# A DiT trunk's first modulation: 24 weight chunks split into high and low halves on ScalarE and GpSimd and multiplied in fp32r

### Which function is being tuned?

```python
def adaln(cond, w_ada, b_ada):
    mod = jax.nn.silu(cond) @ w_ada + b_ada
    return jnp.split(mod, N_MOD, axis=-1)

def modulate(h, shift, scale):
    return h * (1.0 + scale) + shift

sh1, sc1, g1, sh2, sc2, g2 = [m[:, None, :] for m in adaln(c, w_ada[i], b_ada[i])]
hl = modulate(rmsnorm(xl), sh1, sc1)
csh1, csc1, cg1, csh2, csc2, cg2 = adaln(c_ctx, w_ada[i], b_ada[i])
hc = modulate(rmsnorm(xc), csh1, csc1)
yl = hl @ w_qkv          # and v of the context from hc @ w_qkv
```

### What does the change do?

In groups 0 to 2 the SH chunks of the next quarter are no longer multiplied in native fp32. ACT copies each chunk to fp32r (`start_hi`, two slots), Pool subtracts to get `start_lo` (in place of the chunk in its ring of four), and PE multiplies both by `cond_r`, 128 x 4 per tile: the high and low halves of the two conditions. So a chunk takes four fp32r matmuls of 512 columns instead of two native fp32 ones, and the result has four rows, which DVE adds in two steps. Pool's loads into `early_ring` stand in one order with its subtractions. The SC chunks get two slots instead of four, because `start_hi` takes the place of two. The first quarter's chunks stay in native fp32.

```diff
+        start_lo = at("start_lo", [P, 4, 2, ADA_COLS], F32R, at_u + 48 * KB)
+        start_hi = at("start_hi", [P, 2, 2, ADA_COLS], F32R, at_u + 88 * KB)
+        cond_r = at("cond_r", [P, KT, 4], F32R, at_ada + 6 * KB)
...
         def sums_slot(n):
-            return first_x[:, 6 + n % 4, :, :] if n % 4 < 2 else first_c[:, 4 + n % 4, :, :]
+            return first_x[:, 6 + n % 2, :, :]
...
-                sp.wait_ge(start_step, 32 if n < 4 else 32 + 4 * (n - 3))
-                sp.dma_start(sums_slot(n), ada_rows(q, SC1 * P + g * ADA_COLS)).then_inc(sums_full[n % 4], 16)
+                sp.wait_ge(start_step, 32 if n < 2 else 32 + 4 * (n - 1))
+                sp.dma_start(sums_slot(n), ada_rows(q, SC1 * P + g * ADA_COLS)).then_inc(sums_full[n % 2], 16)
...
+            def early_chunk(j, q):
+
+                wait(pool, ada_step, 16 * j + 2 * q - 2)
+                pool.dma_start(early_ring[:, q % 2, :, :],
+                               ada_w[0][:, 2 * q:2 * q + 2, (ADA_FIRST + j) * ADA_COLS:(ADA_FIRST + j + 1) * ADA_COLS]
+                               ).then_inc(early_full[q % 2], 16)
+
+            def split_lo(n):
+
+                pool.wait_ge(start_hi_made, n + 1)
+                nc.gpsimd.tensor_tensor(start_lo[:, n % 4, :, :], start_ring[:, n % 4, :, :], start_hi[:, n % 2, :, :], ALU.subtract
+                                        ).then_inc(start_lo_made, 1)
+
             pool.wait_ge(first_used, 8)
-            for j in range(ADA_WIDE[0]):
+            for g in range(3):
                 for q in range(8):
-
-                    wait(pool, ada_step, 16 * j + 2 * q - 2)
-                    pool.dma_start(early_ring[:, q % 2, :, :],
-                                   ada_w[0][:, 2 * q:2 * q + 2, (ADA_FIRST + j) * ADA_COLS:(ADA_FIRST + j + 1) * ADA_COLS]
-                                   ).then_inc(early_full[q % 2], 16)
+                    if g < ADA_WIDE[0] and q < 2:
+                        early_chunk(g, q)
+                    split_lo(8 * g + q)
+                    if g < ADA_WIDE[0] and q >= 2:
+                        early_chunk(g, q)
...
+            def split_hi(n):
+
+                se.wait_ge(start_full[n % 4], 16 * (n // 4 + 1))
+
+                wait(se, start_used, n - 1)
+                nc.scalar.activation(start_hi[:, n % 2, :, :], start_ring[:, n % 4, :, :], ACT.Copy).then_inc(start_hi_made, 1)
...
+            split_at = (0, 0, 2, 2, 3, 4, 5, 5)
...
+                    if g < 3:
+                        for q in range(8):
+                            if split_at[q] == u:
+                                split_hi(8 * g + q)
...
-                add_mod(SH1 + 4 * g, ps[:, 7, 8:16].rearrange("p (k c) -> p c k", c=2))
+                if g == 0:
+                    add_mod(SH1, ps[:, 7, 8:16].rearrange("p (k c) -> p c k", c=2))
+                for h in range(2 if g > 0 else 0):
+                    if h == 1:
+                        ve.wait_ge(mod_made, 3 * g + 1)
+                    add_mod(SH1 + 4 * g, ps[:, 7, 8:24].rearrange("p (k h c) -> p h c k", h=2, c=2)[:, h, :, :])
...
-                pe.wait_ge(start_full[n % 4], 16 * (n // 4 + 1))
-                multiply(n % 8, start_ring[:, n % 4, :, :]).then_inc(start_used, 1)
+                if n == 0:
+                    pe.wait_ge(cond_split, 2)
+                pe.wait_ge(start_lo_made, n + 1)
+                for t in range(2):
+                    k = 2 * (n % 8) + t
+                    mm(ps[0:4, 6, :], cond_r[:, k, 0:4], start_hi[:, n % 2, t, :], start=(k == 0), stop=False)
+                    last = mm(ps[0:4, 6, :], cond_r[:, k, 0:4], start_lo[:, n % 4, t, :], start=False, stop=(k == 15))
+                last.then_inc(start_used, 1)
```

More of the change, by code:

```diff
@@ L195, in program @@
         broad_sum = at("broad_sum", [P, D], F32, at_u + 80 * KB)
-        mod_rows = at("mod_rows", [2, ADA_COLS], F32, at_ada + 4 * KB)
+        mod_rows = at("mod_rows", [4, ADA_COLS], F32, at_ada + 4 * KB)
         start_sum = at("start_sum", [P, 2, ADA_COLS], F32, at_ada)
@@ L278, in program @@
         start_used = sem("start_used")
-        sums_full = [sem(f"sums_full{n}") for n in range(4)]
+        start_hi_made, start_lo_made, cond_split = sem("start_hi_made"), sem("start_lo_made"), sem("cond_split")
+        sums_full = [sem(f"sums_full{n}") for n in range(2)]
         start_step, start_reduced = sem("start_step"), sem("start_reduced")
@@ L587, in copy_rows @@
                 wait(se, mod_turned, g)
-                nc.scalar.activation(mod_rows[:, :], ps[0:2, 6, :], ACT.Copy).then_inc(mod_copied, 1)
+                n = 2 if g == 0 else 4
+                nc.scalar.activation(mod_rows[0:n, :], ps[0:n, 6, :], ACT.Copy).then_inc(mod_copied, 1)
+            def split_hi(n):
+                se.wait_ge(start_full[n % 4], 16 * (n // 4 + 1))
+                wait(se, start_used, n - 1)
+                nc.scalar.activation(start_hi[:, n % 2, :, :], start_ring[:, n % 4, :, :], ACT.Copy).then_inc(start_hi_made, 1)
             def modulate(g, m):
-                se.wait_ge(mod_made, 2 * g + 2)
+                se.wait_ge(mod_made, 3 * g + 2)
                 xn, dst, table = ((xn_l, xs, vec), (xn_c, cs, ctx_mod))[m]
@@ L624, in keep_v @@
                                      ).then_inc(v_kept, 1)
+            nc.scalar.activation(cond_r[:, :, 0:2], cond[:, :, :].rearrange("p c k -> p k c"), ACT.Copy).then_inc(cond_split, 1)
+            split_at = (0, 0, 2, 2, 3, 4, 5, 5)
             for g in range(4):
@@ L1084, in start_chunk @@
                 else:
-                    ve.wait_ge(sums_full[n % 4], 16 * (n // 4 + 1))
+                    ve.wait_ge(sums_full[n % 2], 16 * (n // 2 + 1))
                     rows = sums_slot(n)
@@ L1128, in _ @@
             low_h(0, 1)
+            ve.wait_ge(cond_split, 1)
+            nc.vector.tensor_tensor(cond_r[:, :, 2:4], cond[:, :, :].rearrange("p c k -> p k c"), cond_r[:, :, 0:2], ALU.subtract).then_inc(cond_split, 1)
             def add_v(n):
@@ L1742, in multiply_next @@
                     pe.wait_ge(mod_copied, n // 8 + 1)
-                pe.wait_ge(start_full[n % 4], 16 * (n // 4 + 1))
-                multiply(n % 8, start_ring[:, n % 4, :, :]).then_inc(start_used, 1)
+                if n == 0:
[6 more added lines that the diff above has]
+                last.then_inc(start_used, 1)
             def make_mods(g):
                 pe.wait_ge(mod_copied, g + 1)
-                wait(pe, mod_made, 2 * g)
+                wait(pe, mod_made, 3 * g - 1)
+                n = 2 if g == 0 else 4
                 for t in range(4):
-                    last = nc.tensor.transpose(ps[:, 7, 8 + 2 * t:10 + 2 * t], mod_rows[:, P * t:P * t + P], ident[0:2, 0:2])
+                    last = nc.tensor.transpose(ps[:, 7, 8 + n * t:8 + n * t + n], mod_rows[0:n, P * t:P * t + P], ident[0:n, 0:n])
                 last.then_inc(mod_turned, 1)
```

### Where does the old version spend its time?

The page is one execution under the profiler, slowest core; times in us unless marked ns, Lnnn a source line. Parts: engine busy times, 40 slices in busy tenths (PEclk is TensorE's granted clock), DMA queues, the critical chain, the costliest instruction groups (busy, mean ns, idle before and its releaser), DMA issues.

```text
span 2649.2 us, 39816 instructions
## 1 busy us (share of the span) xinstructions
PE 2580.8 (97%) x14346; PEld 2184.2 (82%) x14346; DVE 2050.6 (77%) x2711; ACT 1282.9 (48%) x1727; POOL 197.9 (7%) x301
## 2 busy tenths in 40 slices
PE   5999999998999999999999999999999999999998
PEld 3666788876888888888888888888888888888887
DVE  5676988676788888997888799879888877675543
ACT  4322133467655555555444454445555555554443
POOL 1000222000000000110111001101000000000000
PEclk8999999999999999999999999999999999999999
DMA  8764888434567777887889779977688866665553
GB/s 312 274 231 164 295 279 275 141 104 143 167 207 252 262 264 240 285 279 227 278 292 291 247 267 334 326 249 267 212 273 267 266 192 191 189 190 183 186 183 131
DMA packets 464926, 623.53 MB, mean 235 GB/s; under 512 B 18772, under 2 KB 404214, under 8 KB 457616
## 3 DMA queue, kind: packets, MB, share of 16 engines
q1 hardware_dynamic: 424256, 450.94, 51.3%
q0 software_dynamic: 40208, 170.51, 19.7%
q10 hardware_dynamic: 320, 0.13, 0.0%
HBM read 619.41 MB, written 2.10 MB: 235 GB/s over the span
## 4 chain that ended last, share of the span: by engine, by line
PE 85%; DVE 8%; ACT 3%; issue 2%; DMA 2%; SPq 0%; ACTq 0%; POOL 0%; DVEq 0%
PE ps L1878 45%; PE ps L1880 23%; PE ps L1868 5%; PE ps L1869 2%; PE ps L1730 2%; DVE w_lo L1103 2%; PE ps L1786 2%; PE ps L1787 2%; PE ps L1788 2%; DMA raw<-in_sconv_w_in_dram 1%; ACT w_hi L607 1%; DMA first_x<-in_w_ada_dram 1%; DVE ada_sum L1164 1%; ACT rot L656 1%; DVE xm L1330 0%
## 5 line engine op out<-in xcount | busy, mean ns | idle before, releaser
L607 ACT ACTIVATE w_hi<-raw 128x1024 fp32r<-128x1024 f32 (+1 forms) x800 | 829.9, 1040 | 806.2 <-PE ps L1880 495.2
L1103 DVE TENSOR_TENSOR w_lo<-raw,w_hi 128x1024 fp32r<-128x1024 f32 (+1 forms) x800 | 956.3, 1201 | 328.0 <-ACT w_hi L607 325.1
L1878 PE MATMUL ps<-xs,w_hi 128*128 128x512 f32 x2944 | 1038.7, 398 | 2.8 <-DVE w_lo L1103 2.8
L1880 PE MATMUL ps<-xs,w_lo 128*128 128x256 f32 x2944 | 822.1, 279 | 0.0
L1878 PEld LDWEIGHTS ps<-xs,w_hi 128*128 128x128 f32 x2944 | 552.5, 188 | 135.7 <-issue 6.6
L1880 PEld LDWEIGHTS ps<-xs,w_lo 128*128 128x128 f32 x2944 | 555.2, 189 | 3.3 <-issue 3.1
L1878 PE MATMUL ps<-act,w_hi 128*128 128x512 f32 x1408 | 497.6, 398 | 0.0
L1880 PE MATMUL ps<-act,w_lo 128*128 128x256 f32 x1408 | 394.5, 280 | 0.0
L1878 PEld LDWEIGHTS ps<-act,w_hi 128*128 128x128 f32 x1408 | 264.5, 188 | 64.6
L1880 PEld LDWEIGHTS ps<-act,w_lo 128*128 128x128 f32 x1408 | 265.7, 189 | 0.0
L1878 PE MATMUL ps<-xs_sin,w_hi 128*128 128x512 f32 x704 | 250.9, 401 | 2.1 <-DVE w_lo L1103 2.1
(11 more groups left out here) (253 smaller groups left out, 3212.7 us busy)
## 6 DMA issues: line engine op xcount, KB each, us to landing
raw<-in_ffn_w_up_dram SPq DMA_DIRECT2D x352, 512.0 KB, 4.6
ada_ring<-in_w_ada_dram POOLq DMA_DIRECT2D x168, 512.0 KB, 5.3
raw<-in_ffn_w_down_dram SPq DMA_DIRECT2D x128, 512.0 KB, 3.6
raw<-in_attn_w_qkv_dram SPq DMA_DIRECT2D x96, 512.0 KB, 4.9
broad_ring<-in_w_ada_dram POOLq DMA_DIRECT2D x48, 1024.0 KB, 6.3
raw<-in_sconv_w_in_dram SPq DMA_DIRECT2D x96, 512.0 KB, 5.7
raw<-in_ffn_w_down_dram SPq DMA_DIRECT2D x64, 384.0 KB, 3.1
ada_ring_kv<-in_w_ada_dram POOLq DMA_DIRECT2D x40, 512.0 KB, 5.4
```

Source lines behind the costliest of these rows:

```text
L607: nc.scalar.activation(w_hi[:, slot, 0:n_tiles, :], raw[:, slot, 0:n_tiles, :], ACT.Copy).then_inc(hi_made, 1)
L1103: nc.vector.tensor_tensor(w_lo[:, slot, 0:n_tiles, :], raw[:, slot, 0:n_tiles, :], w_hi[:, slot, 0:n_tiles, :], ALU.subtract).then_inc(lo_ ...
L1878: mm(ps[:, bank + m, :], w_hi[:, slot, t, cols], src[:, tile + t, :], start=(is_first and t == 0), stop=False)
L1880: last = mm(ps[:, bank + m, 0:T], w_lo[:, slot, t, cols], src[:, tile + t, 0:T], start=False, stop=(is_last and t == n_tiles - 1))
```

### How fast was the old version?

| | before |
|---|---|
| median of 3 runs | 2650.68 us (2649.69 to 2659.26) |
| the profiled execution's own time, span | 2650.84 us, 2649.2 us |
| PE busy, share of the span | 2580.8 us, 97% |
| DVE busy | 2050.6 us, 77% |
| ACT busy | 1282.9 us, 48% |
| Pool busy | 197.9 us, 7% |
| granted PE clock, mean | 0.99 |
| HBM read | 619.41 MB, 235 GB/s over the span |

### What did the forecast say?

The prediction took PE as the limit in V projection groups 0 to 2 (busy 189.5 of 192.3 us). 2650.7 us less 23 us of matmuls plus some 10 us taken back gave about 2638 us, range 2625 to 2655 us.

### What happened to the run time?

Slower: a run takes 0.55% more time than it did.

| | before | after |
|---|---|---|
| median | 2650.18 us | 2667.09 us |
| range of the runs | 2643.23 to 2659.26 us | 2659.91 to 2673.9 us |
| ratio, 95% interval | | 1.0055 [1.0035, 1.0075] |
| span of the profiled execution | 2649.2 us | 2661.9 us |
| PE / DVE / Pool busy | 2580.8 / 2050.6 / 197.9 us | 2570.4 / 2094.0 / 260.7 us |

By the ratio the kernel got slower by 0.55%; the two medians alone are 0.64% apart, inside the interval. PE is busy for 10 us less and DVE for 43 us more, though the change gave DVE only six additions and one subtraction of 0.2 us or less each.

The account below looks back on a forecast made before the run.

Parts of the forecast that it names:

- TensorE's price: V projection, groups 0 to 2: four fp32r matmuls cost 0.92 us a chunk instead of 1.89; 24 chunks give back 23 us.
- how much of it reaches the path: Groups 0 to 2: all 23 us, 7.8 us a group, on the path; some 10 us taken back, mostly in groups 0 and 1.
- GpSimd's place in front of the loads: GpSimd's subtract sits in front of its next load for VectorE; one risk within the some 10 us taken back.
- the two SC slots: SC chunks have half the slots; one risk within the some 10 us taken back, not priced by itself.
- the hold-up: Groups 0 to 2: GpSimd's subtract and VectorE's two-input operations hold each other up; 30 to 59 us, chance one half.
- the strongest way to the other side: The mutual hold-up of GpSimd's subtract and VectorE's two-input operations; at the upper end the kernel takes 2657 us.
- 2650.7 - 23 + 10: Whole kernel: time before, less 23 us from the matmuls, plus some 10 us taken back, about 2638 us.
- a partial price: The hold-up, if it came, would mostly cost part of its 30 to 59 us; no partial size given.
- its full price: 24 hold-ups at one to two times VectorE's 1.23 us subtract: 30 to 59 us more on VectorE.
- VectorE's sum of 139 us: VectorE's busy time in groups 0 to 2 before; with the hold-up's price 169 to 198 us.
- the 192 us of all three groups: Length of V projection groups 0 to 2 before, 192.3 us, against which VectorE's 169 to 198 us was held.

### Why was the prediction wrong?

The change was forecast at 2638 us, 0.5% faster, in a range of 2625 to 2655 us; the kernel took 2667.09 us, 0.55% slower (ratio 1.0055 [1.0035, 1.0075]).

**The main cause.** GpSimd's 24 subtractions of 128x1024 hold up VectorE operations, above all those that read two tiles of SBUF: a low half of 1.2 us that starts just behind one takes 3.4 us. In the three groups of the V projection VectorE's busy time rose from 140.1 to 183.9 us, 37 of the 44 us in its sums and low halves, which have to be done before a group can end, so TensorE waited. With the subtraction replaced by two fills that read nothing (so that the low halves of the chunks are left out), and all else as in the change, VectorE's sums and low halves had their old lengths (0.746 and 1.220 us), and the kernel took 2641.38 us, 0.3% faster than before. With 16 such subtractions added to the kernel before, whose results nobody needs, it took 2661.68 us, 0.5% slower.

**Right: TensorE's price.** A chunk was to cost 0.92 us instead of 1.89 us, 23 us less in 24 chunks. At the higher clock the trace of the kernel after has 0.92 us, from 65.44 to 66.36.

**Right in size: how much of it reaches the path.** The prediction took 7.8 us off each group, and some 10 us back for VectorE, GpSimd's place in front of the loads and the two SC slots. Without the hold-up (the subtraction cut to eight columns, so that low halves are left out: 2639.23 us) the groups gained 5.3, 0.8 and 9.2 us, 8 us less than the 23, and the forecast of 2638 us would have held. Most of what is missing is in group 1, at whose end TensorE waits 6.6 us in that run for VectorE's last sum of the chunks that GpSimd loads. VectorE has 51 us of work in the group's 68 us, and two loads of SH chunks, issued behind its sums because of the two SC slots, are 15 us of the chain that leads to that wait. How much each of these costs is not shown.

**Wrong: how the hold-up was weighed.** The prediction named the hold-up of VectorE by GpSimd's subtraction as the strongest way to the other side, and priced it at 30 to 59 us of VectorE's time; 43.8 us were measured. But its sum, 2650.7 - 23 + 10, has no term for it. The Trainium skill (SBUF — State Buffer, "Who interferes with whom") says that a VectorE instruction with two SBUF inputs contends with a GpSimd one that reads SBUF. The traces agree on each point that they touch: 3.40 us against 1.22 with two SBUF inputs, 1.209 against 1.214 us with one input in PSUM, and no change of those two-input operations beside fills, which only write. Two steps failed. First, the hold-up stood at nothing in the sum and was given a chance of one half, mostly at a partial price; it came at the middle of its full price. Nearly all of VectorE's work in that time has two SBUF inputs (the V additions, 17 of 140 us, are the main exception). Second, it added the price to VectorE's sum of 139 us and held this against the 192 us of all three groups, as if VectorE could be busy without a break and group 2's room could be lent to the others. It can't: every group ends with a hand-over from VectorE to ScalarE and back (12 us of group 1 are idle on VectorE even after the change), so each group has to be summed by itself. With 44 us spread evenly, 14.6 us a group, groups 0 and 1 have about 62 and 66 us of VectorE's work against 61.7 and 68.8 us of length before, and idle time comes on top; they came out at 68.7 and 78.5 us, 7.0 and 9.7 us longer than before. Only group 2, which has no chunks from GpSimd, had the room, and it alone got faster (65.0 to 61.4 us).

**The wait that looked like the cause.** TensorE waits 23.4 us for split chunks in the changed kernel, and SyncE, with two SC slots instead of four, waits 128.5 us for VectorE's sums. Issuing the chunks one step ahead brought TensorE's wait down to 9.8 us and left the time where it was (ratio to before 1.0058 [1.0036, 1.0081]); two slots in the kernel before cost nothing measurable (1.0011 [0.9995, 1.0027]). TensorE stands where VectorE is late: as this wait shrank, the one for the last sum of group 1 grew from 4.2 to 10.2 us. What the late chunks cost once VectorE is no longer held up was not tested.

### What carries over to other kernels?

Work moved to an engine that looks idle is not free: what it takes from the engine beside it counts, and here GpSimd's subtractions were paid for by VectorE's operations, most of them on two SBUF tiles, at some 0.7 us for each us (24 subtractions of 2.66 us, 64 us in all; 44 us on VectorE). Sum each stage between its hand-overs by itself, for each engine, before a saving on the busiest engine is believed; a stage whose second engine has a quarter of its time free has no room for another third. And test a wait by taking it away: here 14 of a wait's 23 us went, and nothing measurable was gained, because TensorE then waited for VectorE elsewhere.

### What did the runs show of the hardware?

The granted clock fell behind TensorE's stalls. Behind a wait of 4.65 us for a chunk the matmuls of 512 columns follow each other at 0.43 us instead of 0.23 (the lower and the higher of the two levels, 1.2 and 2.4 GHz), for some 5.9 us, from 80.30 to 86.20, in the timeline of the kernel after:

```profile
80.30 0.59 PE L1788 MATMUL ps<-start_hi,cond_r 128*4 128x512 f32 x1 [4.65 <-POOL start_lo L510]
80.68 0.63 PE L1789 MATMUL ps<-start_lo,cond_r 128*4 128x512 f32 x1
81.11 0.63 PE L1788 MATMUL ps<-start_hi,cond_r 128*4 128x512 f32 x1
...
86.20 0.39 PE L1833 MATMUL ps<-w_hi,xs 128*128 128x512 f32 x1
```

The windows of groups 0 and 1 have a mean clock of 0.86 after, and 0.95 and 0.94 before. With the subtraction cut to eight columns, where there are as many matmuls but shorter stalls, it is 0.92 and 0.91, and TensorE is busy for 167.9 us in the three groups instead of 178.7. That fits a stall costing more than its own length; how much of the loss is the clock, no run here separates.

A fill on GpSimd, which reads nothing, left the two-input operations alone but not `tensor_scalar`: the six that begin the SC sums took 1.02 us on average with the fills, 1.00 us with the full subtractions, and 0.48 us with the small ones.
